# One joint table of logarithm and exponential on ScalarE, loaded ahead of each norm's wait

## The chip, the core and the metric

The kernel runs on one core of a Trainium2 chip. A core has five engines that run side by side and meet only through semaphores: TensorE (PE in the profile; PEld is its weight load), VectorE (DVE), ScalarE (ACT), GpSimd (POOL) and SyncE (SP), the last of which issues most of the DMAs here. The metric is the device time of one execution in microseconds; lower is better. ScalarE evaluates its functions from a table that has to be in the engine: an instruction ACT_TABLE_LOAD brings one table, which serves some functions and not others.

## What is computed

Two layers of a diffusion backbone over 1024 latent tokens and 256 context tokens of width 1024. Each layer runs a mixer of four head groups (differential attention, latent attention, gated linear attention, retention), then a SwiGLU feed-forward. Around both stand modulated norms. What the change touches is the inverse root in the norms, and two logarithms of sigmoids:

```python
def rms_norm(x, g):
    xf = x.astype(jnp.float32)
    y = xf * lax.rsqrt(jnp.mean(xf * xf, axis=-1, keepdims=True) + RMS_EPS)
    return (y * g.astype(jnp.float32)).astype(x.dtype)
...
        xl = xl + mod_l[2] * rms_norm(ml, g[1])
        hl = modulate(rms_norm(xl, g[2]), mod_l[3], mod_l[4])
        xl = xl + mod_l[5] * rms_norm(swiglu(hl, ffn_w_in[l], ffn_w_out[l]), g[3])
...
    q = (rms_norm(q_c, q_g) @ w_uq).reshape(B, L, N_H, MLA_NOPE + MLA_ROPE)
    kv = (rms_norm(kv_c, kv_g) @ w_ukv).reshape(B, L, N_H, MLA_NOPE + HEAD_DIM)
...
    log_gamma = jax.nn.log_sigmoid(decay_logits.astype(jnp.float32))
    gates = [jax.nn.log_sigmoid((g @ w_gate[d] + b_gate[d]).astype(jnp.float32)) ...]
```

## The kernel before

Features lie on the 128 partitions and tokens along the free dimension. The large products are made in float32 out of three passes (lines L1084, L1085, L1086: high by high, low by high, high by low), so each weight and each activation is first split into a high part (a rounding copy on ScalarE) and a low part (a subtraction on VectorE, L2105). TensorE is therefore fed by ScalarE and VectorE all the time.

A layer goes through `project` (input projection, latent norms, gates, rotations), `scan`, `attend`, `finish`, `mix_out` (output projection), and then for each of two or three blocks of tokens `hidden` and `project_back` (the feed-forward). Nothing sets an order but the program: each engine executes its own list in the order in which it is written, and waits on semaphores. Between the stages stands `handover`, at which all five engines wait for one another.

A norm's sum of squares is made by TensorE with a matrix of ones, into PSUM. ScalarE then computes the inverse root in place: Ln of the mean, a drain, and Exp of minus one half of that. This happens in

- `root(...)`, 19 times: the norms of a whole residual stream or of a sublayer's output. Its Ln is L1576, its Exp L1578. VectorE scales with the result (L2110, L2129). Two calls stand in each `mix_out` (the norm of the first token block's output, and the norm of the stream that it is added to), eleven in the `hidden` stages, woven in between the units of the feed-forward by `renew_at`, two in the second layer's `project`, one at the very start and one at the very end.
- `keep_side(s)` of kind "sum" in `project`, 11 times: the latent norms. Ln is L1674, Exp L1676. VectorE multiplies with the root (L2217), and TensorE multiplies that by the small weights (L1187 and L1197, called `side` there).

The log of a sigmoid is computed from an Exp and an Ln of 1 plus it: `decay_logs` (Exp L1605, Ln L1607, then another Exp L1608) and `gate_logs` (Exp L1706, Ln L1708), once per layer each; `chunk_decays` (Exp L1712) follows later in the layer. Silu (L1993 in `hidden`, L1876 in `finish`) and Sqrt (L1872 in `finish`) come from other tables.

No line of the kernel before asks for a table. The compiler's pass puts an ACT_TABLE_LOAD ahead of each activation whose function isn't in the table that is in the engine; Ln and Exp get two different ones.

Of the kernel before, what the change touches and what calls it, by code (L numbers as in the profile page):

```python
# [74 lines left out]
ACT_LO = ACT_HI + KH * FFN_T  # L75
W_AT = ACT_LO + KH * FFN_T
UNIT = KH // 2 * P


def lambda_init(layer):  # L80
# [4 lines left out]
def build(nc, t):  # L85

    ctx = ExitStack()
    with ctx:
# [5 lines left out]
        def sem(name):  # L94
            if name not in made:
                made[name] = ctx.enter_context(nc.semaphore(name))
            return made[name]
# [19 lines left out]
        def region(start, *dims, parts=P, dtype=F32):  # L117
            size = 1
            for d in dims:
                size *= d  # L120
            assert start + size <= ARENA
            key = (start, size, dtype is F32R)
            if key not in placed:
                name = f"{'part' if dtype is F32R else 'region'}_{start}_{size}"
                placed[key] = nc.alloc_sbuf_tensor_at(name, [P, size], dtype, offset=arena_at + 4 * start)
            a = placed[key][0:parts, :]
            if len(dims) == 2:
                a = a.rearrange("p (a b) -> p a b", a=dims[0])
            if len(dims) == 3:
                a = a.rearrange("p (a b c) -> p a b c", a=dims[0], b=dims[1])  # L130
            if len(dims) == 4:
                a = a.rearrange("p (a b c d) -> p a b c d", a=dims[0], b=dims[1], c=dims[2])
            return a
# [7 lines left out]
        def bank(b, n=BANK, parts=P):  # L141
            return psum[0:parts, b * BANK:b * BANK + n]
# [180 lines left out]
        def unit_slots(block):  # L323

            second = W_AT if block[2] == FFN_T else ACT_HI + KH * block[2]
            return [W_AT, second], [W_AT + i * UNIT for i in (1, 3)], [W_AT + i * UNIT for i in (2, 4)]
        assert W_AT + 5 * UNIT <= ARENA

        WF = [[W_AT + i * KD * P for i in range(3)], [W_AT + 3 * KD * P, W_AT + 3 * UNIT, W_AT + 3 * UNIT + KD * P]]
        SILU_AT = W_AT + 3 * UNIT + 2 * KD * P
        assert 3 * KD * P <= 2 * UNIT + KD * P and 4 * KD * P <= 3 * UNIT

# [158 lines left out]
        def side_index(l, kind, which, a=None):  # L494
            return [s for s, x in enumerate(SIDES[l]) if x[0] == kind and x[1] == which and a in (None, x[2])][-1]

        def side_bank(s):
            return 4 + (s + 1) % 4
# [1046 lines left out]
        def _(act):  # L1545
# [11 lines left out]
            def first_modulation():  # L1557
                for b in range(5):
                    act.wait_ge(sem("rope_turned"), b + 1)
                    nc.scalar.copy(ROPE_T.rearrange("p w t c -> p (w t c)")[:, b * BANK:(b + 1) * BANK], bank(b)  # L1560
                                   ).then_inc(sem("rope_kept"), 1)
                for k in range(KD):
                    square(RENEWALS[0], k)
                root(RENEWALS[0].x_root(), "x_summed", 0, "x_root")
                for c in range(ADA_FIRST // ADA_M):
                    act.wait_ge(sem("ada0_made"), c + 1)
                    nc.scalar.copy(ADA_ROWS0[:, c * BANK:(c + 1) * BANK], bank(c)
                                   ).then_inc(sem("ada0_kept"), 1)
                for i in range(GROUP):
                    item_hi(0, i)  # L1570
                handover("act", act)

            def root(r_at, summed, count, name):

                act.wait_ge(sem(summed), count + 1)
                activation(r_at, r_at, ACT.Ln, scale=1.0 / D, bias=eps[:, 0:1])  # L1576
                act.drain()
                activation(r_at, r_at, ACT.Exp, scale=-0.5).then_inc(sem(name), 1)  # L1578
# [16 lines left out]
            def norm(i):  # L1595
                r = alone(i)
                root(r.y_root(), "y_summed", r.grown, "y_root")
                handover("act", act)

            def project(l):  # L1600
                r = alone(2 * l)

                def decay_logs():
                    act.wait_ge(sem("dec_abs"), l + 1)
                    activation(dec_t[:], dec_t[:], ACT.Exp, scale=-1.0)  # L1605
                    act.drain()
                    activation(dec_t[:], dec_t[:], ACT.Ln, bias=1.0)  # L1607
                    activation(lam_e[:], lam_s[:], ACT.Exp).then_inc(sem("dec_ln"), 1)  # L1608

                def between(u):  # L1610

                    if not r.has_y:
                        if u < 6:
                            for k in range(4 * (u % 2), 4 * (u % 2) + 4):
                                round_h(r, k, 1 + u // 2)
                    elif u < 2:
                        for k in range(4 * u, 4 * u + 4):
                            square(r, k)
                    elif u == 4:
                        root(r.x_root(), "x_summed", r.given, "x_root")  # L1620
                    elif u in (5, 6):
                        for k in range(4 * (u - 5), 4 * (u - 5) + 4):
                            round_h(r, k)

                def keep_z(z, src, scale):
                    at = Z_USES.index(z)
                    if at >= 2:
                        m, which_, a_ = Z_USES[at - 2]
                        act.wait_ge(*side_kept(m, side_index(m, "perm", which_, a_)))
                        if Z_USES[at - 2][1] == "mr":  # L1630
                            before = Z_USES[at - 2]
                            act.wait_ge(sem("side_made"), SIDE_BASE[before[0]] + side_index(before[0], "gate", 1, before[2]) + 1)
                    return nc.scalar.mul(ZR[at % 2][:, 0:src.shape[-1]], src, scale)
# [30 lines left out]
                def keep_side(s):  # L1664
                    kind, which, a, n, _ = SIDES[l][s]
                    if kind in ("perm", "vals", "turn"):
                        return
                    b = side_bank(s)
                    act.wait_ge(sem("side_made"), SIDE_BASE[l] + s + 1)
                    if kind == "gate":  # L1670
                        activation(region(R_GZ, 2, N)[:, which, a:a + n], bank(b, n), ACT.Identity, bias=bgate[:, which:which + 1]
                                   ).then_inc(sem(f"side_kept{b}"), 1)
                    elif kind == "sum":
                        activation(bank(b, n), bank(b, n), ACT.Ln, scale=1.0 / (KVR if which == "kv" else QR), bias=eps[:, 0:1])  # L1674
                        act.drain()
                        activation(bank(b, n), bank(b, n), ACT.Exp, scale=-0.5).then_inc(sem("latent_root"), 1)  # L1676
                    elif kind in ("keys", "nope"):
                        o = STAGED.index((l, kind, which, a))
                        if o >= 4:
                            act.wait_ge(sem(f"slot_out{o % 4}"), 16 * (o // 4))  # L1680
                        nc.scalar.mul(OS[o % 4][:, 0:n], bank(b, n), 1.0 if kind == "keys" else MQ ** -0.5
                                      ).then_inc(sem(f"side_kept{b}"), 1)
                    elif kind == "rope":
                        keep_z((l, "qr", a), bank(b, n), MQ ** -0.5).then_inc(sem(f"side_kept{b}"), 1)
                    else:
                        if which >= ADA_M and which % ADA_M == 0:
                            act.wait_ge(sem("side_made"), SIDE_BASE[l] + side_index(l, "turn", which // ADA_M - 1) + 1)
                        nc.scalar.copy(P_ROWS[:, which % ADA_M * P:(which % ADA_M + 1) * P], bank(b, P)).then_inc(sem(f"side_kept{b}"), 1)
# [13 lines left out]
                    last.then_inc(sem("fall_ready"), 1)  # L1702

                def gate_logs():
                    act.wait_ge(sem("gate_abs"), l + 1)
                    activation(GATE_ABS, GATE_ABS, ACT.Exp, scale=-1.0)  # L1706
                    act.drain()
                    activation(GATE_ABS, GATE_ABS, ACT.Ln, bias=1.0).then_inc(sem("gate_ln"), 1)  # L1708
# [1175 lines left out]
```

## Time and profile before

| | us |
|---|---|
| median of three runs | 3799.58 |
| the three runs | 3799.58, 3801.11, 3794.07 |
| the profiled execution | 3808.02 |
| its span, first to last instruction | 3806.2 |

The profiled execution has 1.8 us outside its span. Over the span the engines are busy as follows: PE 3463.4 us (91%), PEld 2934.3 us, DVE 1657.9 us (44%), ACT 1522.3 us (40%), POOL 361.1 us (9%). The mean granted clock of TensorE is 0.941 of full speed, where 1 is 2.4 GHz and 0.5 is 1.2 GHz. Stages by time in the first layer: `project` to 471 us, `scan` to 571, `attend` to 908, `finish` to 1015, `mix_out` to 1146, the feed-forward to 2092. In the second: `project` to 2479, `scan` to 2572, `attend` to 2869, `finish` to 2940, `mix_out` to 3046, the feed-forward to 3784, and the last norm to the end.

Times in the rows are microseconds from the span's start unless a column says otherwise. "idle before" is how long that engine had nothing to execute ahead of an instruction, and what the arrow names is what ended it. In the chain of work that ended last, each piece is a stretch of time and what occupied it.

### The profile page before, as it was taken

The numbers are of one execution on the slowest core, as the hardware profiler recorded it, in microseconds if no ns is written. First come the engines' busy times: TensorE is split into PE (matmuls) and PEld (weight loads), VectorE is DVE, ScalarE is ACT, GpSimd is POOL, SyncE is SP. The second block draws the span as 40 slices with busy tenths as digits, with TensorE's granted clock in tenths as the row PEclk, the third lists the DMA queues.
The fourth block names the chain that finished last, engine by engine and source line by source line (L and its number), as shares of the span: only waits on it lengthen the run. The fifth ranks groups of instructions, "written<-read, shape, count | busy, mean of one in ns | idle before, by whom it ended". The sixth has DMA issues, their size and how long they took to land.

```text
span 3806.2 us, 58743 instructions
## 1 busy us (share of the span) xinstructions
PE 3463.4 (91%) x22660; PEld 2934.3 (77%) x22660; DVE 1657.9 (44%) x2517; ACT 1522.3 (40%) x2441; POOL 361.1 (9%) x401
## 2 busy tenths in 40 slices
PE   6999988995699999999999899978994999999997
PEld 5878965774487878999999778966772778888886
DVE  4224136885433532543543324137885444224323
ACT  4232125885233432532532332126883433223222
POOL 0241020001001100100100142020001010000000
PEclk9999967998699999999999999969996999999999
DMA  6124350004314323433433424450004242234223
GB/s 215 47 92 140 106 147 27 27 25 151 139 50 149 110 88 100 160 126 123 155 120 106 111 73 135 127 147 19 27 21 158 72 144 97 92 98 138 99 89 105
DMA packets 241848, 395.30 MB, mean 104 GB/s; under 512 B 56352, under 2 KB 175328, under 8 KB 239008
## 3 DMA queue, kind: packets, MB, share of 16 engines
q1 hardware_dynamic: 223888, 331.15, 27.7%
q0 software_dynamic: 17808, 62.08, 4.4%
q8 instruction: 101, 1.65, 0.2%
q14 instruction: 51, 0.42, 0.0%
HBM read 331.88 MB, written 61.28 MB: 103 GB/s over the span
## 4 chain that ended last, share of the span: by engine, by line
PE 73%; issue 5%; PEld 5%; DVE 5%; DMA 5%; ACT 4%; DVEq 2%; SPq 1%; ACTq 0%; PEldq 0%; POOL 0%
PE psum L1084 18%; PE psum L1086 18%; PE psum L1085 18%; PE psum L1370 5%; PE psum L1400 4%; PEld psum L1086 2%; PEld psum L1084 2%; ACT region L1830 2%; PEld psum L1085 2%; PE psum L1097 2%; PE psum L1387 1%; DMA region<-in_ada_w 1%; DVE part L2105 1%; DMA region<-in_ffn_out 1%; PE psum L1331 1%
## 5 line engine op out<-in xcount | busy, mean ns | idle before, releaser
L1084 PE MATMUL psum<-part,part 128*128 128x512 f32 (+2 forms) x4304 | 1541.5, 358 | 67.3 <-DVE part L2105 56.7
L1085 PE MATMUL psum<-part,part 128*128 128x512 f32 (+2 forms) x4304 | 1513.6, 352 | 0.0
L1086 PE MATMUL psum<-part,part 128*128 128x512 f32 (+2 forms) x4304 | 1513.1, 352 | 0.0
L2105 DVE TENSOR_TENSOR part<-region,part 128x1024 fp32r<-128x1024 f32 (+4 forms) x460 | 551.3, 1200 | 1169.0 <-ACT part L1923 527.7
L1084 PEld LDWEIGHTS psum<-part,part 128*128 128x128 f32 x4304 | 820.0, 191 | 175.5 <-issue 83.7
L1085 PEld LDWEIGHTS psum<-part,part 128*128 128x128 f32 x4304 | 820.6, 191 | 86.9 <-issue 6.7
L1086 PEld LDWEIGHTS psum<-part,part 128*128 128x128 f32 x4304 | 820.0, 191 | 78.0
L1923 ACT CAST part<-region 128x1024 fp32r<-128x1024 f32 x220 | 231.0, 1050 | 451.3 <-PE psum L1086 441.2
L1830 ACT ACTIVATE region<-psum,region 128x1280 f32<-128x1280 f32 (+1 forms) x216 | 267.4, 1238 | 53.4 <-DVE region L2417 30.8
L1914 ACT CAST part<-region 128x1408 fp32r<-128x1408 f32 x80 | 109.9, 1373 | 378.6 <-DMA region<-in_ffn_out 263.7
L1839 ACT COPY region<-psum 128x512 f32<-128x512 f32 (+1 forms) x400 | 191.4, 516 | 98.2 <-PE psum L1387 89.8
L2417 DVE TENSOR_REDUCE region<-psum 128x1 f32<-128x1280 f32 (+1 forms) x152 | 200.2, 1318 | 50.6 <-PE psum L1370 50.5
L1400 PE MATMUL psum<-region,region 128*64 128x128 f32 x2624 | 164.5, 281 | 30.3 <-ACT region L1830 29.5
L1387 PE MATMUL psum<-ident,region 128*128 128x128 f32 x1312 | 183.6, 277 | 2.8 <-DVE region L2429 2.2
L1400 PEld LDWEIGHTS psum<-region,region 128*64 128x64 f32 x2624 | 146.1, 140 | 47.6 <-issue 41.6
L1370 PE MATMUL psum<-region,region 96*128 96x512 f32 (+1 forms) x400 | 165.1, 549 | 6.7 <-SPq L189 4.7
L1387 PEld LDWEIGHTS psum<-ident,region 128*128 128x128 f32 x1312 | 153.5, 142 | 19.9 <-DVE region L2429 3.4
L2748 POOL DMA_DIRECT2D region<-xdram x28 | 20.3, 728 | 1394.3 <-PE psum L1140 988.2
L1997 ACT CAST part<-region 128x512 fp32r<-128x512 f32 (+1 forms) x110 | 63.6, 578 | 208.5 <-DVE region L2600 208.5
L1370 PEld LDWEIGHTS psum<-region,region 96*128 96x128 f32 x400 | 74.8, 202 | 74.1 <-issue 66.8
L1370 PE MATMUL psum<-part,part 96*128 96x512 f32 (+1 forms) x400 | 119.7, 404 | 5.2 <-ACT region L1830 5.1
L1662 ACT COPY region<-psum 128x256 f32<-128x256 f32 x48 | 17.9, 373 | 264.9 <-PE psum L1086 264.8
(210 smaller groups left out, 2882.3 us busy)
## 6 DMA issues: line engine op xcount, KB each, us to landing
region<-in_ffn_in SPq DMA_DIRECT2D x220, 512.0 KB, 3.3
region<-in_ffn_out SPq DMA_DIRECT2D x80, 704.0 KB, 4.0
region<-in_ada_w SPq DMA_DIRECT2D x14, 2048.0 KB, 13.6
region<-in_ada_w SPq DMA_DIRECT2D x40, 512.0 KB, 4.5
proj<-region SPq DMA_DIRECT2D x96, 128.0 KB, 3.1
region<-xdram POOLq DMA_DIRECT2D x20, 512.0 KB, 6.0
region<-in_w_out SPq DMA_DIRECT2D x16, 512.0 KB, 3.3
xdram<-region POOLq DMA_DIRECT2D x32, 256.0 KB, 2.6
```

The lines of the kernel that those rows point to most:

```text
L1084: mm(out, a[0], b[0], start=start, stop=False)
L1085: mm(out, a[0], b[1], start=False, stop=False)
L1086: return mm(out, a[1], b[0], start=False, stop=stop)
L1370: last = mm(psum[:, at:at + w], q, k[:, c:c + w], start=True, stop=True)
L1387: last = nc.tensor.transpose(bank(a.bank(q, p))[:, (kt - first) * P:(kt - first + 1) * P], src[:, kt * P:(kt + 1) * P], ident[:])
L1400: last = mm(psum[(1 - w) * HD:(2 - w) * HD, at:at + P], v, A_PT[h % 2][w][:, kt, :], start=(kt == 0), stop=(kt == a.nk - 1), skip_group_ch ...
L1830: activation(out[:, 0:a.nk * P], psum[:, at:at + a.nk * P], ACT.Exp, bias=A_NM[:, m:m + 1], accum_out=A_L[:, m:m + 1]).then_inc(sem("exp_d ...
L1839: nc.scalar.copy(A_PT[h % 2][q % 2][:, first:end, :].rearrange("p a b -> p (a b)"), bank(a.bank(q, p), (end - first) * P)).then_inc(sem("p ...
L1914: nc.scalar.copy(region_r(hi[j], kk * P), region(raw[j], kk * P)).then_inc(sem("wb_hi"), 1)
L1923: nc.scalar.copy(region_r(WF[half][1], KD * P), region(WF[half][0], KD * P)).then_inc(sem(f"wf_hi{half}"), 1)
L2105: return v.tensor_tensor(lo, x, hi.bitcast(F32), ALU.subtract)
L2417: v.tensor_reduce(A_NM[:, m:m + 1], psum[:, at:at + a.nk * P], AX.X, ALU.max, negate=True).then_inc(sem("max_ready"), 1)
```

## The change

A call `preload_act_table_set` with the name of a table that holds both Ln and Exp stands at the head of `root`, `decay_logs`, `gate_logs` and the "sum" branch of `keep_side`, ahead of the wait. No arithmetic is changed.

```diff
+LN_EXP = "natural_log_exp_and_others"
...
             def root(r_at, summed, count, name):
 
+                nc.scalar.preload_act_table_set(LN_EXP)
                 act.wait_ge(sem(summed), count + 1)
                 activation(r_at, r_at, ACT.Ln, scale=1.0 / D, bias=eps[:, 0:1])
                 act.drain()
...
                 def decay_logs():
+                    nc.scalar.preload_act_table_set(LN_EXP)
                     act.wait_ge(sem("dec_abs"), l + 1)
...
                     b = side_bank(s)
+                    if kind == "sum":
+                        nc.scalar.preload_act_table_set(LN_EXP)
                     act.wait_ge(sem("side_made"), SIDE_BASE[l] + s + 1)
...
                 def gate_logs():
+                    nc.scalar.preload_act_table_set(LN_EXP)
                     act.wait_ge(sem("gate_abs"), l + 1)
```

The change adds lines, so line numbers of the two kernels differ by one to six: L1676 before is L1681 after, L1578 is L1580, L1941 is L1947.

On ScalarE, around a latent norm in the first layer's `project` (the load that starts at 289.10 us in the trace of the kernel before); `region_512_59` is one of two buffers of the latent queries, the PSUM tile holds the sum. Before:

```order
L1633 ACTIVATE region_512_59<-psum 128x384 [waits side_kept6,unit_made]
L1674 ACT_TABLE_LOAD
L1674 ACTIVATE psum<-psum,eps 128x384 [waits side_made]
L1676 ACT_TABLE_LOAD
L1676 ACTIVATE psum<-psum 128x384
L1662 COPY region_256_74<-psum 128x256 [waits value_out0,side_made,unit_made]
```

and after:

```order
L1636 ACTIVATE region_512_59<-psum 128x384 [waits side_kept6,unit_made]
L1673 ACT_TABLE_LOAD
L1679 ACTIVATE psum<-psum,eps 128x384 [waits side_made]
L1681 ACTIVATE psum<-psum 128x384
L1665 COPY region_256_74<-psum 128x256 [waits value_out0,side_made,unit_made]
```

The load between Ln and Exp is gone; the one ahead of Ln stays where it was, and the wait hangs on Ln in both.

On ScalarE, the second root of the first layer's `mix_out`, between the last copies of one token block's output and the first of the next. Before:

```order
L1941 ACTIVATE region_1280_14725<-psum 128x512 [waits yb_made,sq_added]
L1943 COPY region_10240_6769<-psum 128x512
L1576 ACT_TABLE_LOAD
L1576 ACTIVATE psum<-psum,eps 128x512 [waits y_summed]
L1578 ACT_TABLE_LOAD
L1578 ACTIVATE psum<-psum 128x512
L1941 ACTIVATE region_1280_14725<-psum 128x384 [waits yb_made,sq_added]
```

and after:

```order
L1947 ACTIVATE region_1280_14734<-psum 128x512 [waits yb_made,sq_added]
L1949 COPY region_10240_6769<-psum 128x512
L1576 ACT_TABLE_LOAD
L1578 ACTIVATE psum<-psum,eps 128x512 [waits y_summed]
L1580 ACTIVATE psum<-psum 128x512
L1947 ACTIVATE region_1280_14734<-psum 128x384 [waits yb_made,sq_added]
```

Again one load fewer, and nothing else has moved. Over the whole program ScalarE's list holds 88 table loads before and 54 after. The other engines' lists hold the same instructions in the same order.

## Rows read from the trace of the kernel before

**Rows 1.** The page: busy time of each engine, and the chain that ended last.

```profile
PE 3463.4 (91%) x22660; PEld 2934.3 (77%) x22660; DVE 1657.9 (44%) x2517; ACT 1522.3 (40%) x2441; POOL 361.1 (9%) x401
...
PE 73%; issue 5%; PEld 5%; DVE 5%; DMA 5%; ACT 4%; DVEq 2%; SPq 1%; ACTq 0%; PEldq 0%; POOL 0%
```

**Rows 2.** ACT's groups by line: count, busy us, mean ns, idle before.

```profile
L1578 ACT ACT_TABLE_LOAD x19 | 24.4, 1283 | 1.0
...
L1676 ACT ACT_TABLE_LOAD x11 | 14.1, 1283 | 0.6
```

**Rows 3.** ACT in time: start, us, what; around one latent norm.

```profile
291.00 1.28 ACT L1676 ACT_TABLE_LOAD   x1
```

**Rows 4.** Chain of work in order of time, same place: start, us, what.

```profile
290.39 0.56 ACT psum L1674
...
292.29 0.48 ACT psum L1676
...
293.33 0.56 DVE region L2217
```

**Rows 5.** ACT in time, a copy, a drain (not shown), an activation.

```profile
484.89 0.21 ACT L1782 COPY region<-psum 128x64 f32<-128x64 f32 x1 [2.42 <-PE psum L1269]
485.21 1.27 ACT L1760 ACTIVATE region<-region 128x1280 f32<-128x1280 f32 x1
```

**Rows 6.** PE in time, with its idle time before, after latent norms.

```profile
193.54 1.53 PE L1187 MATMUL psum<-region,region 128*128 128x384 f32 x4 [0.28 <-DVE region L2217]
...
239.21 2.38 PE L1197 MATMUL psum<-region,region 128*128 128x512 f32 x5 [0.93 <-DVE region L2217]
...
266.78 2.50 PE L1197 MATMUL psum<-region,region 128*128 128x384 f32 x7 [0.74 <-DVE region L2217]
...
294.02 2.37 PE L1197 MATMUL psum<-region,region 128*128 128x384 f32 x4 [4.32 <-DVE region L2217]
...
2312.49 1.96 PE L1197 MATMUL psum<-region,region 128*128 128x512 f32 x4 [2.32 <-DVE region L2217]
```

**Rows 7.** Chain in order of time, first layer's mix_out.

```profile
1094.75 0.66 ACT psum L1576
...
1096.77 0.58 ACT psum L1578
...
1113.36 0.48 DVE region L2551
```

**Rows 8.** PE with its idle time before, same stretch.

```profile
1108.34 0.44 PE L1084 MATMUL psum<-part,part 128*128 128x384 f32 x1 [0.64 <-ACT region L1943]
1113.89 0.91 PE L1140 MATMUL psum<-region,ones 128*128 128x384 f32 x2 [1.09 <-DVE region L2551]
```

**Rows 9.** ACT in a hidden stage, and in the second layer's mix_out.

```profile
1177.08 1.05 ACT L1923 CAST part<-region 128x1024 fp32r<-128x1024 f32 x1 [0.21 <-PE psum L1086]
...
3043.52 0.60 ACT L1941 ACTIVATE region<-psum 128x512 f32<-128x512 f32 x1 [3.62 <-PE psum L1086]
```

**Rows 10.** The last norm: chain in order of time.

```profile
3786.99 4.35 DMA region<-xdram
```

**Rows 11.** Gate logarithm on ACT and the next weight load on SP, in time.

```profile
330.57 2.35 ACT L1708 ACTIVATE region<-region 128x2560 f32<-128x2560 f32 x1
...
332.81 0.55 SPq L864 DMA_DIRECT2D region<-in_ada_w  x1
```

**Rows 12.** Windows: stretch, us, PE, PEld, DVE, ACT, POOL busy, granted clock, DMA.

```profile
294.60:298.00 3.40, 3.40 (x6) 1.70 (x6) 0.21 (x1) 0.49 (x1) 2.48 (x3) 0.50 0.00 0
150.10:155.00 4.90, 2.50 (x6) 1.07 (x7) 3.75 (x6) 1.54 (x3) 2.19 (x2) 1.00 0.00 0
...
2189.00:2199.20 10.20, 9.97 (x20) 5.96 (x20) 2.67 (x5) 0.00 (x0) 4.42 (x6) 0.50 0.04 10
```

**Rows 13.** PE with its idle time before, at those stretches.

```profile
152.50 0.70 PE L1172 MATMUL psum<-region,perm 128*128 128x512 f32 x1 [2.40 <-DVE region L2209]
...
2188.39 0.70 PE L1172 MATMUL psum<-region,perm 128*128 128x256 f32 x2 [2.40 <-DVE region L2209]
```


## The prediction

> **What bounds the kernel now.** I began with the page. TensorE is busy for 91% of the span and holds 73% of the chain that ended last, while ScalarE is busy for 40% and holds 4% of that chain [rows 1]. So time taken from ScalarE counts only where TensorE stood idle for it, and the reading has to go place by place. The groups by line then give the price of what is removed: every table load took 1283 ns, 19 of them ahead of the Exp of `root` and 11 ahead of the Exp of the latent norms [rows 2]. Third, ScalarE in time around one norm shows the order load, Ln, load, Exp [rows 3]. Fourth, the idle time of TensorE behind the norms shows which of them it waits for [rows 6, 8], and the chain shows through what [rows 4, 7, 10].
>
> **What the change removes.** The program order has 88 loads before and 54 after, so 34 go: 19 in `root`, 11 in the latent norms, 2 in `decay_logs`, and 2 with the gate logs, since `gate_logs` and `chunk_decays` together keep one of two. At 1.283 us [rows 2] that is 43.6 us of ScalarE's busy time, 1522.3 to 1478.7. All of the 34 stood between two activations. The load ahead of Ln was already in front of the wait in the kernel before, and the order shows it in the same place after. "Ahead of the wait" therefore brings nothing at the places below; only "no load between" does.
>
> **What one removed load is worth on a path.** The Ln of the norm at 290.39 took 0.56 and ended at 290.95; Exp began at 292.29, 1.34 us later [rows 4], with the load from 291.00 to 292.28 in between [rows 3]. Without the load the drain remains. The nearest row for an activation behind a drain alone: a copy ended at 485.10, the next activation began at 485.21, 0.11 later [rows 5]. I take 1.34 - 0.11 = 1.23 us, hardly below the load's own 1.28, which is the upper bound.
>
> **Where TensorE waits for it: latent norms.** The root goes to VectorE (L2217) and then to TensorE, which feeds that product to a small matrix multiplication. Six of the eleven norms are followed by idle time of TensorE that L2217 ended. In the first layer it is 0.28, 0.93, 0.74 and 4.32 us [rows 6]; in the second 0.28 (at 2234.07, the same pattern as at 193.54) and 2.32 [rows 6]. The gain at each is the smaller of the idle time and 1.23: 0.28 + 0.93 + 0.74 + 1.23 + 0.28 + 1.23 = 4.69 us. The other five norms are finished before TensorE asks for them, hidden behind its projection matmuls: nothing. What is late next? At the two long ones the same chain remains, only shorter: ScalarE's copy of the unit, the first load, Ln, Exp, L2217. At the short ones TensorE's own matmuls. Later transfers in `project` are issued when TensorE finishes a unit, so they shift along with it.
>
> **Where TensorE waits for it: `mix_out`.** In the first layer the chain runs through the root: Ln at 1094.75, Exp at 1096.77, then without a break through VectorE and ScalarE to L2551 at 1113.36 [rows 7]. TensorE is idle for 0.64 and 1.09 us on the way [rows 8], 1.73 together, more than 1.23. The whole 1.23 arrives. In the second layer ScalarE, two steps behind the root, waits 3.62 us for TensorE before L1941 at 3043.52 [rows 9]: the delay of the root has been absorbed, 0.
>
> **Where nothing is gained.** Eleven roots in the `hidden` stages: ScalarE's next weight copy had to wait for TensorE even with both loads in front of it, 0.21 us in the row at 1177.08 [rows 9], and no idle time of TensorE names a root. The cover is TensorE's unit of matmuls; if it were gone, each would cost up to 1.28. Very last norm: the chain runs through the load of the stream from memory, 3786.99 to 3791.34 [rows 10], and the scaled stream is added only then, so root and load are both hidden, 0. Gate logs: Ln ran from 330.57 to 332.92, while the next modulation weights, for which TensorE waits after that, were issued by SyncE at 332.81 [rows 11], before Ln had ended; 0. Decay logs are off every path. First norm and the two of the second layer's `project`: no idle time of TensorE behind them, 0.
>
> **What it adds.** The joint table serves every later Exp too, the softmax among them. No row shows it at work. The nearest rows are an Exp of 1280 columns from its present table, 1.27 us [rows 5], and a Ln of 2560 columns from another, 2.35 us [rows 11]: less than twice, so nothing hints that the rate hangs on the table. I take 0. As the upper bound, 1% on ScalarE's 4% of the chain [rows 1], 152 us, is 1.5 us; below zero there is no reason. The explicit calls at `decay_logs` and `gate_logs` may reload a table that is already in; both lie ahead of a wait or replace a load.
>
> **Sum.** 4.69 + 1.23 = 5.92 us. The profiled execution of 3808.0 us (span 3806.2 and 1.8 around it) would come to 3802.1; it lay 8.4 above the median of the three runs. Of the median, 3799.58 - 5.92 = 3793.7 us, 0.16%. About 0.2% (7.6 us) is what a measurement of this kernel can tell from no change, so the likeliest verdict is "within".
>
> **A price against mine.** The rows put the load's end and the start of Exp 0.01 us apart [rows 3, 4], so a switch costs 1.28 here and no more. The Trainium skill, page "ScalarE: Activation LUTs", section "What ACT_TABLE_LOAD costs", has about 1283 ns for the load and about 1380 ns for a drain, some 2.66 us per switch; an estimate by it would more than double the gain where the idle time allows. The trace agrees with the first number and shows no second one. Rival four below is that case, worked from rows.
>
> **The rivals.**
> One, the clock gives more. After the 4.32 us of idle time that ends at 294.02 [rows 6], TensorE ran from 294.6 to 298.0 at a granted clock of 0.50, that is 1.2 GHz [rows 12]: half of 3.4, 1.7 us, is lost. With 1.23 less idle ahead it may stay at full speed. And two equal idle times of 2.40 us [rows 13] had unequal ends: at 152.50 the clock stayed at 1.00, at 2188.39 it was 0.50 from 2189.0 to 2199.2 [rows 12], costing up to 5.1. All of this is shifted by some us and may fall out otherwise. Gain 5.92 + 1.7 to 5.1: 3792.0 to 3788.6.
> Two, the clock takes it back: one more halved stretch at a place such as 152.50, 1.7 to 5.1 us: 3795.4 to 3798.8.
> Three, nothing arrives, because another input of the same product is late, or the change doesn't do what it says and a load still stands between: 3799.6. The order speaks against the second half.
> Four, a switch costs a second 1.28 us outside its row, 2.57 in all: 0.28 + 0.93 + 0.74 + 2.57 + 0.28 + 2.32 + 1.73 = 8.85, 3790.7. Against it stand the 0.01 us above.
> Five, slower: the clock again, in the `project` stages, where each layer has a 2.40 us gap that decides about up to 5.1 us. To end over 0.2% slower it must take 5.92 + 7.6 = 13.5 us, so three more stretches of 10.2 us at half clock than now: 3799.6 - 5.9 + 15.3 = 3809.0. The trace has one of that kind there [rows 12]; three more need three gaps that now go without.
>
> **How the numbers follow.** Forecast 52% (own range 3791 to 3797), rival one 26%, two 12%, three 5%, four 2%, five 3%. Faster by over 0.2% (below 3792.0) are one, four and 4 points from the lower edge of the forecast: 32%. Slower is five, 3%. The rest, 65%, is within. The range leaves out five, the outer part of one, and what the runs' own spread of 7 us (3794.07 to 3801.11) may add beyond: 3787 to 3801.
>
> **What would show it.** ScalarE has 54 table loads and about 1479 us busy, none on the lines of Exp. From Ln's end to Exp's start are some 0.1 us. Idle time of TensorE behind L2217: none at the three short places, about 3.1 at the fourth, none and about 1.1 in the second layer; behind `mix_out` of the first layer some 0.5 in all. The last norm still ends on the transfer from memory. Softmax Exps keep their mean. I'm wrong if those idle times stay, if the Exp takes longer from the joint table, or if stretches at 0.50 in number differ by more than two.

## The result, and the profile after

| | before | after |
|---|---|---|
| median of seven runs each, us | 3797.46 (3794.07 to 3801.11) | 3786.17 (3783.48 to 3791.84) |
| ratio, 95% interval | | 0.9972 (0.9960 to 0.9984) |
| profiled execution, us | 3808.02 | 3791.07 |
| its span, us | 3806.2 | 3789.3 |

The change is faster by 0.28%, 10.6 us between the means with 3.3 on either side. The changed kernel ran in two more sets, beside the kernel before on the same chip: 0.9974 (0.9963 to 0.9985) and 0.9974 (0.9964 to 0.9984). The means of these two sets lie 7.7 +/- 4.2 and 10.3 +/- 3.3 us apart; the ratio on record for the first of them, 0.9974, would be 9.9 us, so it is not the plain ratio of the means. The three differences of means weighted together give **9.8 us, with 1.9 on either side**. The forecast was 5.9, and the time fell 0.8 us below the lower end of the range. The 17 us between the two spans are no measure of it: a second profiled execution of the kernel before, shown below, has a span of 3795.7.

The page after, in its busy times and the chain that ended last [rows 1]:

```profile
PE 3455.9 (91%) x22660; PEld 2931.5 (77%) x22660; DVE 1662.8 (44%) x2517; ACT 1479.3 (39%) x2407; POOL 362.1 (10%) x401
...
PE 75%; PEld 5%; issue 5%; DVE 4%; DMA 4%; ACT 4%; DVEq 2%; SPq 1%; ACTq 0%; PEldq 0%; POOL 0%
```

ScalarE has 34 instructions and 43.0 us less, and both its share of the chain and the shape of the chain are as they were. The groups of ScalarE by line show that the loads ahead of the two Ln (L1576 and L1673) stayed and that none is left on the lines of Exp [rows 2]:

```profile
L1576 ACT ACT_TABLE_LOAD x19 | 24.4, 1283 | 0.6 <-SPq L190 0.3
...
L1673 ACT ACT_TABLE_LOAD x11 | 14.1, 1283 | 0.2
```

ScalarE in time at the root of the first `mix_out` [rows 7] has Ln and Exp side by side:

```profile
1091.23 0.66 ACT L1578 ACTIVATE psum<-psum,eps 128x512 f32<-128x512 f32 x1 [6.77 <-PE psum L1135]
1091.96 0.58 ACT L1580 ACTIVATE psum<-psum 128x512 f32<-128x512 f32 x1
```

Ln ends at 1091.89 and Exp begins 0.07 us later. It is 0.07 at 29 of the 30 pairs of `root` and the latent norms, and was 1.34 or 1.35 at all 30 before. The exception is the norm that had 4.32 us of idle time behind it, here in the chain in order of time (start, us, what), where Exp began 0.35 after Ln [rows 4]:

```profile
289.48 0.56 ACT psum L1679
290.04 0.35 issue
290.39 0.48 ACT psum L1681
```

TensorE in time, with its idle time, at the sites of [rows 6] and [rows 8]:

```profile
195.10 1.45 PE L1188 MATMUL psum<-region,region 128*128 128x384 f32 x4
...
239.55 4.45 PE L1198 MATMUL psum<-region,region 128*128 128x512 f32 x10
...
292.12 2.23 PE L1198 MATMUL psum<-region,region 128*128 128x384 f32 x5 [3.16 <-DVE region L2223]
...
1109.09 0.91 PE L1141 MATMUL psum<-region,ones 128*128 128x384 f32 x2 [1.10 <-DVE region L2557]
...
2299.46 1.10 PE L1198 MATMUL psum<-region,region 128*128 128x512 f32 x2 [1.04 <-DVE region L2223]
```

The short waits are gone, and 3.16 and 1.04 us are left of 4.32 and 2.32. In `mix_out` the 0.64 us is gone and the 1.09 stayed.

**A removed wait is worth more than its idle time.** The row at 195.10 has lost 0.28 us of idle time and one thing more. Here is the same place before and after, TensorE in time; in the kernel before:

```profile
192.93 0.34 PE L1086 MATMUL psum<-part,part 128*128 128x384 f32 x1
193.54 1.53 PE L1187 MATMUL psum<-region,region 128*128 128x384 f32 x4 [0.28 <-DVE region L2217]
194.91 1.02 PE L1172 MATMUL psum<-region,perm 128*128 128x512 f32 x2
```

and in the changed one:

```profile
194.93 0.33 PE L1087 MATMUL psum<-part,part 128*128 128x384 f32 x1
195.10 1.45 PE L1188 MATMUL psum<-region,region 128*128 128x384 f32 x4
196.39 1.02 PE L1173 MATMUL psum<-region,perm 128*128 128x512 f32 x2
```

From the start of the last matmul of the unit to the start of L1172, the first thing behind the norm's product, went 194.91 - 192.93 = 1.98 us, and now 196.39 - 194.93 = 1.46: 0.52 less, where 0.28 stood as idle. Matmuls here start every 0.17 us but each shows 0.33, so a row that ends ahead of a wait covers 0.16 us in which the next one would already have started; and the first group after a wait is 0.08 longer (1.53 against 1.45). That makes 0.24 us a wait, beyond its idle time. Measured so, from the start of a matmul well ahead of a site to one well behind it, in the profiled executions of the kernels with and without the load there, the sites gave 0.52, 1.17, 0.98, 0.9, 0.52 and 1.28 us behind the six norms and 1.28 in `mix_out`, together 6.65. The 0.9, at the long wait, is without the clock's part, which follows below, and it is the loosest of them: there the executions with the load differ among themselves by 1.1 us and those without it by 0.6, where the others repeat to some 0.04. Why this site gave less than a whole load is open. In all three executions of the changed kernel Exp began there 0.28 us later behind Ln than elsewhere, but with the joint table in the norms alone (below) it began 0.07 behind Ln and the stretch was as long.

**Two sites that no idle time names.** The same comparison run over the whole list of matmuls finds two more places that differ in every execution with the two loads of before and in none with the joint table ahead of the roots. Both are roots in the first layer's feed-forward. TensorE in time in the kernel before, at one of them:

```profile
1540.80 0.34 PE L1086 MATMUL psum<-part,part 128*128 128x384 f32 x1
1541.07 0.41 PE L1084 MATMUL psum<-part,part 128*128 128x384 f32 x1
1541.32 0.34 PE L1085 MATMUL psum<-part,part 128*128 128x384 f32 x1
```

The first two starts are 0.27 us apart where all the others are 0.17, and the second matmul took 0.41 instead of 0.33; with the change both are as everywhere. The matmul came late by less than the overlap, so there is no idle time and no releaser in the row, and yet 0.17 us were lost, here and at a second place, 0.34 in all. The sites together give **7.0 us**. No further place is longer in every execution with the loads of before at norms and roots than in every one without them; at two, near 1394 and 3299, those without are the longer, by 0.1 to 0.2. What else differs changes from one execution to the next, the stretches at a granted clock of 0.50 (halved stretches, below) among it.

The softmax Exps, which now come from the joint table, took what they took before. One line of the kernel, shortest, median and longest in ns; before:

```profile
L1830 ACT ACTIVATE region<-psum,region x216: 463/1328/1372, 575.1 to 2857.6; 128x1280 f32<-128x1280 f32 x96, 128x256 f32<-128x256 f32 x12
```

and after:

```profile
L1836 ACT ACTIVATE region<-psum,region x216: 465/1328/1371, 572.9 to 2839.9; 128x1280 f32<-128x1280 f32 x96, 128x256 f32<-128x256 f32 x12
```

### The profile page after: what moved, and what is told of

Same layout as the page of the kernel before. It is cut to its first block, busy times and chain, and to the rows that moved or that the text cites. A ratio compares the mean times of both kernels' runs of the same rounds, so it can differ in the third digit from the quotient of the medians.

```text
span 3789.3 us, 58708 instructions
## 1 busy us (share of the span) xinstructions
PE 3455.9 (91%) x22660; PEld 2931.5 (77%) x22660; DVE 1662.8 (44%) x2517; ACT 1479.3 (39%) x2407; POOL 362.1 (10%) x401
## 4 chain that ended last, share of the span: by engine, by line
PE 75%; PEld 5%; issue 5%; DVE 4%; DMA 4%; ACT 4%; DVEq 2%; SPq 1%; ACTq 0%; PEldq 0%; POOL 0%
PE psum L1085 19%; PE psum L1087 18%; PE psum L1086 18%; PE psum L1371 5%; PE psum L1401 4%; PEld psum L1087 2%; PEld psum L1085 2%; ACT region L1836 2%; PEld psum L1086 2%; PE psum L1098 2%; PE psum L1388 1%; DMA region<-in_ada_w 1%; PE psum L1332 1%; PE psum L1173 1%; DVEq L2415 1%
## 5 line engine op out<-in xcount | busy, mean ns | idle before, releaser
L1388 PEld LDWEIGHTS psum<-ident,region 128*128 128x128 f32 x1312 | 154.9, 143 | 21.9 <-DVE region L2435 5.9
L2754 POOL DMA_DIRECT2D region<-xdram x28 | 20.3, 729 | 1392.8 <-PE psum L1141 987.0
```

The costliest lines, as they stand in the source:

```text
L1388: last = nc.tensor.transpose(bank(a.bank(q, p))[:, (kt - first) * P:(kt - first + 1) * P], src[:, kt * P:(kt + 1) * P], ident[:])
```

## The experiments

The question left is where 9.8 us come from when the sites named ahead give 5.9. The theory: from those sites alone, with a size that was taken too small. The rivals: from the many roots in the feed-forward, from the logarithms of the gates and the decay, or from the clock. Differences below are between the means of the runs and those of the kernel before, with half of a 95% interval; the ratios are those on record. Single runs of one kernel spread by some 4 us (standard deviation), so each difference carries 2 to 6 us; the three shortest sites themselves repeat to 0.04 us.

**The parts alone.** A tuple names the places that have the joint table; the others ask for the two tables of before.

```diff
+JOINT, DOUBLE = ('sum',), ()
+def ahead(part):
+    nc.scalar.preload_act_table_set(LN_EXP if part in JOINT else "natural_log")
+def between_two(part):
+    if part not in JOINT:
+        nc.scalar.preload_act_table_set("exp_and_others")
+    elif part in DOUBLE:
+        nc.scalar.preload_act_table_set(LN_EXP)
...
+                ahead(part)
                 act.wait_ge(sem(summed), count + 1)
                 activation(r_at, r_at, ACT.Ln, scale=1.0 / D, bias=eps[:, 0:1])
                 act.drain()
+                between_two(part)
```

Only the latent norms:

> Only the 11 latent norms (L1674/L1676) use the joint table; the 19 roots and the two logarithms of sigmoids keep two separate tables, with a load between the functions, as before. Theory A (the prediction's places): -4.7 us against the kernel before, about 3793. Theory B (the roots hold the unforeseen 5 us): also -4.7 here, since it speaks of the roots. Theory C (any shift of some us changes which stretches run at half clock, so the surplus comes with whatever change): -4.7 with a further 1 to 5 us, 3788 to 3792. In the profile: no idle time of TensorE behind L2217 at 193, 239 and 267 us, about 3.1 at 294.

Ratio 0.9987 (0.9978 to 0.9996), -5.5 +/- 2.7 us, where the six sites and the clock's part (worked out below), 5.4 + 1.2, would give 6.6. The idle times at the six sites are those of the full change (0, 0, 0, 3.09, 0, 1.05), and `mix_out` kept its 0.65 and 1.09.

Only `root`, `JOINT = ('root',)`:

> Only the 19 roots (L1576/L1578) use the joint table; latent norms and logarithms of sigmoids keep two. Theory A: -1.2 us, from the first layer's mix_out alone, about 3796. Theory B (roots in the hidden stages and in the second layer's project are worth the rest): -6 us, about 3791. Theory C: -1.2 and a further 1 to 5 us either way.

Ratio 1.0002 (0.9993 to 1.0010), +0.1 +/- 3.3. In the trace `mix_out` between two equal matmuls took 38.69 us instead of 39.97, so 1.28 did arrive there; the runs can't show so little. The six idle times behind the norms are back (0.28, 0.93, 0.74, 4.38, 0.28, 2.33).

Only the logarithms, `JOINT = ('logs',)`:

> Only the two logarithms of sigmoids of each layer (decay and gates) use the joint table: 84 loads. With the norms alone at -4.9 us and the roots alone at about 0 in the runs so far, this is the last part that could hold a surplus. Theory A: 0. Rival: -3 to -5 us, by way of the values' stores and the modulation weights, whose transfers follow the gate logarithms.

Ratio 0.9993 (0.9984 to 1.0003), -1.5 +/- 2.6: no effect that can be told from none.

Norms and roots, the logarithms as before, `JOINT = ('sum', 'root')`:

> The joint table ahead of the norms' sums and ahead of the roots, but the gates' and the decay's logarithms go back to the two loads of before. The theory that the gain lies in the eight sites alone says: idle of TensorE behind the six latent norms 0 / 0 / 0 / 3.1 / 0 / 1.1 us, the root at 1108 free of its 0.64, the first mix_out stage some 1.2 us shorter, and the whole gain of the change, 5.9 us below before, with nothing missing. The rival, that the change gains 3 to 5 us beyond the sites, divides: if the surplus comes from the logarithms, this kernel stays at 5.9 below before and the change itself stands 1.5 to 3 us lower; if it comes with norms and roots together, this kernel stands 9 to 10 us below before, level with the change.

Ratio 0.9976 (0.9966 to 0.9986), -9.0 +/- 3.3, level with the change, which had -10.3 +/- 3.3 beside it on that chip. So the logarithms do not carry the surplus. One or two us of it the runs can't exclude, as both differences, 1.5 and 1.4 us, point that way; but no place in the lists of matmuls differs between all executions with and without the joint table at the logarithms.

**The load put back where TensorE waits.** The joint table everywhere, but loaded once more between Ln and Exp in the latent norms and in the second root of `mix_out`: `JOINT = ('root', 'sum', 'logs', 'mix')`, `DOUBLE = ('sum', 'mix')`.

> As the changed kernel, but a second load of the same joint table stands between Ln and Exp of the 11 latent norms and of the second root of each mix_out, the places where the prediction saw a gain. 21 loads stay away. Theory A: no gain left, 3797, within 0.1% of the kernel before. Theory B: -5 us, about 3792. The profile should have the idle times of TensorE behind L2217 of before: 0.28, 0.93, 0.74, 4.32, 0.28, 2.32.

Ratio 0.9997 (0.9988 to 1.0006), -1.2 +/- 2.7, and every idle time of before is back (0.28, 0.93, 0.74, 4.10, 0.66, 1.09, 0.28, 2.32). This kernel keeps the shorter roots in the feed-forward and at the logarithms, and it has nearly the time of the kernel before. Against the change it is 8.6 +/- 3.3 us slower (9.8 - 1.2), by the loads of the eleven norms and of the one root in each `mix_out` alone: nearly all of what the change gains, surplus included, hangs on them.

**The load doubled.** The change with two loads between Ln and Exp of the latent norms.

```diff
                         act.drain()
+                        nc.scalar.preload_act_table_set("natural_log")
+                        nc.scalar.preload_act_table_set(LN_EXP)
```

> As the changed kernel, with two loads (of two different tables) between Ln and Exp of the 11 latent norms, 2.6 us more than in it and 1.3 more than in the kernel before. Against the kernel before, theory A: the six places on the path pay 1.28 each, 7.7 us, and up to five more where the cover is thinner than 1.28; less 1.2 for the root in mix_out: +6.5 to +12, about 3805 to 3810. If the norms aren't on the path: 0.

Ratio 1.0033 (1.0023 to 1.0044), +13.1 +/- 3.1. The idle times are 1.56, 2.22, 2.03, 5.32, 1.56 and 3.61: each is 1.28 to 1.29 above that of the kernel before, with the one exception at 294, where it is 1.00 above the 4.32 of the first profile and 0.94 to 1.47 above the 4.38 to 3.85 of all executions with one load. So one load delays TensorE by its 1.28 us, and no second 1.28 comes with it. And two places that never had half clock now do. TensorE in time at the third site, with idle time, and then windows (stretch, us, PE, PEld, DVE, ACT, POOL busy, granted clock, DMA) behind the second, third and fourth:

```profile
273.57 0.88 PE L1198 MATMUL psum<-region,region 128*128 128x384 f32 x2 [2.03 <-DVE region L2225]
```

```profile
243.70:247.00 3.30, 3.30 (x5) 1.24 (x5) 0.89 (x2) 0.00 (x0) 1.85 (x2) 0.50 0.00 0
274.40:277.70 3.30, 3.30 (x7) 1.77 (x6) 0.48 (x2) 0.00 (x0) 2.18 (x3) 0.50 0.00 0
301.70:308.40 6.70, 4.91 (x8) 2.82 (x9) 1.96 (x4) 1.30 (x4) 3.19 (x5) 0.50 0.08 30
```

With 0.93 and 0.74 us of idle time these two stretches ran at full clock, with 2.22 and 2.03 at 1.2 GHz, for 3.41 us each, which costs 1.7. The fourth site has 6.83 us of it. From matmul to matmul the second site grew by 2.98 us, 1.28 for the load and 1.7 for the clock. All places together, 7.7 for the loads, 3.4 at the two new halved stretches, 1.4 for the longer one and 1.6 off for the roots, come to 10.9 us, inside the interval.

**How thick the cover of the other roots is.** The change with three more loads between Ln and Exp of each of the eleven roots in the feed-forward (`extra` is 3 there and 0 elsewhere).

```diff
+                for table in ("exp_and_others", "natural_log", LN_EXP)[:extra]:
+                    nc.scalar.preload_act_table_set(table)
```

> As the changed kernel, with three loads between Ln and Exp of the 11 roots in the hidden stages, 2.6 us more on ScalarE at each than in the kernel before. It measures the cover there. Theory A: where a block has 512 tokens the weight copy behind the root has some 3 us to spare, 0; where it has 384 tokens (four roots in the first layer) about 0.9, so 4 x 1.7 = 7 us at most: 0 to +7 against the changed kernel. Theory B (roots in the hidden stages are on the path already): +28 us, 2.6 at each of 11.

Ratio 1.0017 (1.0007 to 1.0026), +6.4 +/- 2.3 against before. The waits of TensorE for VectorE's line L2608, which follows a root (us in all, times, longest), where the change has none. In the first layer's feed-forward:

```profile
PE psum L1085 <- DVE region L2608: 11.1, 5, 2.5
```

and in the second layer's:

```profile
PE psum L1085 <- DVE region L2608: 0.9, 3, 0.5
```

The first layer's feed-forward took 954.9 us, about 16 more than otherwise; the second layer's took 731.3, within the 730 to 733 of the others. Three loads are 3.85 us. At one of the two longest waits, 2.50 us of idle time, the stretch from matmul to matmul grew by 2.77, so 1.08 was covered. The kernel before had one load between, 1.28, by 0.20 more than that cover: this is the first of the two places of 0.17 us above. In the second layer most of the three loads was covered, but not all: the three places with waits grew by 0.43, 0.74 and 0.45 us.

**The same two kernels again.** The kernel before:

> The kernel before, unchanged, for a second profiled execution. If the first profiled execution was an unlucky one, its span falls from 3806.2 to some 3797 us, with the same idle behind the six latent norms (0.28 / 0.93 / 0.74 / 4.3 / 0.28 / 2.3) and less idle at the arrivals of transfers; if the 17 us between the two first profiles were the change's, the span stays near 3806.

Ratio 1.0002 (0.9991 to 1.0013), span 3795.7, idle behind the norms 0.27, 0.93, 0.74, 3.85, 0.27, 2.32. The first profiled execution of the kernel before was an unlucky one by 10 us, in longer waits (323 us of TensorE's idle time for 317) and more half clock (450 us for 436).

The changed kernel, twice:

> The changed kernel once more, on the chip and in the rounds of the three kernels beside it. Theory A (all gain is TensorE's idle time behind six latent norms and one root, 5.9 us; the rest of the 11 us measured first is the spread of runs): 5 to 8 us under the kernel before. Theory B or C (another 5 us is real): 10 to 12 us under it.

Ratio 0.9974, -7.7 +/- 4.2.

> The changed kernel, unchanged, on the same chip as the kernel with joint norms and roots. The theory of the eight sites says 5.9 us below before; the two sets of runs so far gave 10.6 and 7.7 below, each with 3 to 3.6 us on either side. A third of 7 to 11 would leave a surplus that no site accounts for; one of 4 to 7 would leave the sites alone.

Ratio 0.9974, -10.3 +/- 3.3, span 3784.6. Its window just behind the long wait is at full clock, where [rows 12] had 0.50. Beside it the first profiled execution of the change, which kept the halved stretch; after_third first:

```profile
294.00:297.40 3.40, 3.40 (x11) 2.07 (x12) 0.77 (x2) 0.98 (x2) 2.00 (x3) 1.00 0.29 109
```

```profile
293.50:296.80 3.30, 3.30 (x7) 1.75 (x6) 0.00 (x0) 0.98 (x2) 2.46 (x4) 0.50 0.00 0
```

Over all profiled executions: with the load between at this norm (idle 3.85 to 4.38) five of five have half clock there, four for 3.41 us and one for 6.83; without it (idle 2.55 to 3.16) three of six. That is 1.2 stretches against 0.5, each worth 1.7 us: about **1.2 us** of gain, in the mean. It is an estimate from few executions: if the three unhalved ones fell among the eleven by chance, all three would lie on the side without the load one time in eight. The kernels below, with 0.59 and 1.52 us of idle time there, had no halved stretch, and two loads, with 5.32, had 6.83 us of one.

The same count at the other place of that kind, behind the 2.40 us of idle time of [rows 13] in the second layer, has all five halved with the loads of before, for 8.9 us in the mean, and four of the same six without them, for 6.8 in the mean. The granted clock there in after_third, where [rows 12] have 0.50:

```profile
2180.90:2191.10 10.20, 9.97 (x38) 6.82 (x38) 3.65 (x7) 1.54 (x3) 4.45 (x7) 1.00 0.04 11
```

Half of the difference is 1.0 us, and it is less certain still. Its idle time is 2.40 us in every execution, so a shift of some us ahead of it is all that the change alters there.

**Beyond the change: no load where the table is in.** The change reloads the joint table even where no other has come between. Here a flag, cleared at each Silu and Sqrt, leaves those loads out: 36 instead of 54.

```diff
+            loaded = [False]
+            def joint_table():
+                if not loaded[0]:
+                    nc.scalar.preload_act_table_set(LN_EXP)
+                loaded[0] = True
...
-                nc.scalar.preload_act_table_set(LN_EXP)
+                joint_table()
```

> As the changed kernel, but the joint table is not loaded again where it is still in: 36 loads in place of 54. At the latent norms the load ahead of Ln goes too, which at two places stands on the path (idle 3.16 and 1.04 us left there in the changed kernel). Theory A: a further 1.28 + 1.04 = 2.3 us, and 8.2 in all: about 3789 if the changed kernel's true gain is 5.9, 3784 if it is the measured 11.3. Theory C: the same with several us either way.

> The changed kernel with a load left out wherever the joint table is still in, 36 loads instead of 54. Beyond the change it takes 2.57 us of idle behind the norm at 294, with the 3.4 us stretch at half clock behind it, and 1.04 behind the norm at 2312: 3.6 us, and half of 3.4 more if the clock's part is real, 5.3 in all. So 9.5 to 11.2 below before if the change gives 5.9, and 13 to 15 below if the change's surplus is real. It should be the fastest of all.

Ratios 0.9971 (0.9959 to 0.9983) and 0.9956 (0.9943 to 0.9970), -12.6 +/- 2.2 and -17.3 +/- 5.9. It has the lowest median of each of its two sets; only the second had the change beside it, from which it differs by 6.9 +/- 5.8 us. The load ahead of Ln, which the change left in place, lay on the path at the two long waits: the copy of the unit, the load and Ln follow each other there. TensorE in time in the second run:

```profile
289.94 3.46 PE L1198 MATMUL psum<-region,region 128*128 128x384 f32 x10 [1.52 <-DVE region L2233]
```

There is no half clock behind it in either run, and no idle time at the second layer's long wait. Matmul to matmul it took 20.3 and 20.4 us at the first where the change took 21.9 (at full clock) or 23.7 (with the halved stretch), and 27.10 for 28.38 at the other, 2.9 us for the two without the clock. On ScalarE all calls for the joint table stand on one line of the helper now, 16 loads where the change has 34 on four lines:

```profile
L1552 ACT ACT_TABLE_LOAD x16 | 20.5, 1283 | 0.6 <-SPq L190 0.3
```

## Where the prediction held and where it missed

**What bounds the kernel, and which sites count: right in the main.** The same six norms and the one root in `mix_out` gave all but 0.34 of the 7.0 us; at the other five norms, the gates and the decay the traces show nothing.

**34 loads fewer, no effect on the rate of Exp: right.** ScalarE has 1479.3 us for the 1478.7 worked out, and the softmax Exp kept its 1328 ns.

**One removed load, 1.23 us: somewhat low.** The copy and the drain of [rows 5] gave 0.11 for what remains between Ln and Exp; it is 0.07. The load is worth its full 1.28, the value named as the upper bound, at the second layer's long wait and in `mix_out`, and 0.9 at the norm at 294. Doubling shows the 1.28 from the other side.

**The gain at each site as the smaller of the idle time and 1.23: the step that failed in the sum.** It reads the idle time of TensorE as all that a wait costs. By rows it costs 0.24 more, so the gain is the smaller of the idle time plus 0.24 and 1.28. That gives 0.52, 1.17, 0.98 where 0.28, 0.93 and 0.74 stood, and again 0.52 in the second layer. The seven terms measured 6.65 where 5.92 was said. The second term that was mis-sized in the sum is the clock, which stood there at nothing.

**`mix_out`: the gain right, its working not.** The whole load arrived, 1.28. But it didn't come out of both idle times (0.64 and 1.09). Only the first went, and a third one with it, 0.21 at 1103.25, which the rows ahead of the prediction don't have; TensorE in time in the kernel before:

```profile
1103.25 0.44 PE L1084 MATMUL psum<-part,part 128*128 128x384 f32 x1 [0.21 <-ACT region L1943]
```

With their restarts these two gave 0.78 and 0.50, 1.28 together. The wait of 1.09 is there with either kernel: VectorE's chain ahead of it and TensorE's units had both moved by then, by the same amount. The idle time of about 0.5 that was forecast is 1.10.

**The rival that the clock gives more: half right, and missing from the sum.** At the first of its two places the halved stretch behind the long wait comes in half of the executions now instead of all, 1.2 us in the mean. The other one, behind 2188.39 [rows 13], came in 11 of 14 executions, in all six with a load between Ln and Exp of the norms and in five of eight without one; whether the change has a part in that stays open. Taken as "one or none" the effect looked like a rival; it should have stood in the sum as a term between 0 and 1.7.

**The other rivals.** The clock did not take anything back at the place that was named: at 152.50 no execution was halved. A second 1.28 us at each switch fell: removal gives 1.28 and doubling adds 1.28. The Trainium skill, page "ScalarE: Activation LUTs", section "What ACT_TABLE_LOAD costs", lists about 1283 ns for the load and a drain of about 1380 ns beside it. The rows agree with the first; the second lies in no row here and in none of the shifts, so the measured 1.28 us decides.

**Feed-forward roots, 0: nearly right.** They gave 0.34 us, at two of the eleven. The row at 1177.08 [rows 9] had 0.21 to spare and was taken to stand for all; at these two, with matmuls of 384 columns, TensorE's unit is shorter, and the cover, 1.08 us, ended 0.20 below the load. That no idle time of TensorE names a root was true, and no proof.

**The last norm: right.** Its chain still runs through the stream's load, in order of time:

```profile
3770.26 4.14 DMA region<-xdram
3774.40 0.03 issue
3774.42 0.75 DVE region L2122
```

**The numbers.** Of the 7.5 us between 3793.7 and 3786.17, 2.1 is the reference (a median of 3797.46 over seven runs instead of 3799.58 over three), 1.1 the size of the sites (7.0 for 5.9) and 1.2 the clock. That leaves 3.1, as much as the comparison's own uncertainty of 3.3. Over three sets, 7.0 + 1.2 = 8.2 stands against 9.8 +/- 1.9. The 1.6 between them can't be told from nothing by these runs. The uncertain 1.0 at the clock's other place may be part of it, and no further place in the traces has it; whether something small is still missing stays open. The range was too narrow at its lower end: it took the place of three runs' median as known, and that alone moved by 2.1 us. From the median of seven runs the same range would begin at 3784.9 and hold the result, with the sum short all the same. The chance of 65% for "within 0.2%" came from a gain of 0.16%, close to the bound, with a restart left out that could only add to it; near even would have been better founded.

## What to carry to other kernels

Where two functions alternate, ask for a table that holds both, ahead of the wait, and ask once for a run of uses rather than at each: a load took its 1.28 us here whether or not the table was already in, and leaving out the loads still in front of Ln gave 2.9 us more at two places of the traces and some 3 to 7 by the means. Count the gain only at places where the bottleneck engine waits for that chain, as idle time plus the restart, 0.24 us here, capped by what was removed; one long wait gave less than that cap, 0.9 for 1.28. A long wait of TensorE also has to be priced with the halved clock that follows it, as a chance times its cost, in the sum and not beside it.

## What the runs showed of the chip

A wait of TensorE costs 0.24 us more than the idle time in its row, 0.16 of overlap with the matmul before and 0.08 on the first group after, and one shorter than the overlap has no idle time at all. The halved clock came behind idle times of 2.03 and 2.22 us with two loads in the norms, at places where it never came behind 0.74 and 0.93, and it came behind one of 2.5 to 3.2 in three of six executions; but behind 2.32 us in the second layer it came in only one of five, and behind 2.40 at 152.50 never, so the idle time alone doesn't decide it. When it came at these places, it was 3.41 us long, or twice that. And executions of one and the same kernel differ by up to 19 us (3786.17 to 3804.70 for the kernel before on one chip). The spans of the fourteen profiled executions lie 24 us apart; what is left of them after TensorE's idle time and half of its time at half clock comes to 3251 to 3263 us, 12 apart, so waits and halved stretches make up about half of the spread.
